# VectorE instead of GpSimd makes the low part of every weight unit

**Profile.** The page is one execution under the profiler, slowest core; times in us unless marked ns, Lnnn a source line. Parts: engine busy times, 40 slices in busy tenths (PEclk is TensorE's granted clock), DMA queues, the critical chain, the costliest instruction groups (busy, mean ns, idle before and its releaser), DMA issues.

```text
span 975.7 us, 12680 instructions; the slowest of 8 cores (963.9 to 975.7 us)
## 1 busy us (share of the span) xinstructions
PE 882.7 (90%) x4732; PEld 746.6 (77%) x4732; DVE 751.5 (77%) x1074; ACT 511.8 (52%) x771; POOL 471.1 (48%) x212
## 2 busy tenths in 40 slices
PE   6899889999889999979988879889897989899996
PEld 4677667887668787768876768788787869899984
DVE  4779987889997888997879868856897684467425
ACT  6475454675544675444646445455453534535474
POOL 3334542334443334442345444544553555778975
PEclk9899999999999999999999989999999999999998
DMA  8432215342214242221253333443253335475652
GB/s 258 144 107 76 76 44 173 108 130 65 81 49 151 80 158 87 65 65 52 80 162 92 125 101 105 123 137 119 88 149 94 100 100 158 130 258 183 189 176 84
DMA packets 39373, 115.17 MB, mean 118 GB/s; under 512 B 3568, under 2 KB 12176, under 8 KB 39312
## 3 DMA queue, kind: packets, MB, share of 16 engines
q1 hardware_dynamic: 28640, 102.79, 34.0%
q10 hardware_dynamic: 10672, 11.57, 4.0%
HBM read 113.27 MB, written 1.08 MB: 117 GB/s over the span
## 4 chain that ended last, share of the span: by engine, by line
DVE 46%; PE 26%; ACT 12%; issue 12%; DMA 2%; ACTq 1%; POOL 0%; DVEq 0%; SPq 0%
DVE conv_out L1123 12%; DVE conv_out L1127 11%; PE bank L1363 7%; PE bank L1365 7%; PE bank L1364 7%; ACT conv_out L817 2%; DVE cs L1252 2%; ACT cbuf L816 2%; DVE xdd L1151 2%; DVE state L1174 1%; DVE xdd_lo L1162 1%; ACT w_hi L728 1%; ACT L823 1%; DVE cbuf L1120 1%; PE bank L1456 1%
## 5 line engine op out<-in xcount | busy, mean ns | idle before, releaser
L687 POOL TENSOR_TENSOR w_lo<-w_raw,w_hi 128x1024 fp32r<-128x1024 f32 x174 | 429.6, 2478 | 397.5 <-ACT w_hi L728 397.3
L1363 PE MATMUL bank<-h_hi,w_hi 128*128 128x512 f32 (+2 forms) x920 | 338.5, 368 | 6.8 <-ACT conv_out L817 4.8
L1365 PE MATMUL bank<-h_hi,w_lo 128*128 128x512 f32 (+2 forms) x920 | 330.5, 359 | 0.0
L1364 PE MATMUL bank<-h_lo,w_hi 128*128 128x512 f32 (+2 forms) x920 | 330.5, 359 | 0.0
L728 ACT ACTIVATE w_hi<-w_raw 128x1024 fp32r<-128x1024 f32 x174 | 182.8, 1056 | 76.9 <-DMA w_raw<-in_units 59.7
L1363 PEld LDWEIGHTS bank<-h_hi,w_hi 128*128 128x128 f32 x920 | 176.0, 191 | 34.5 <-ACT conv_out L817 8.9
L1365 PEld LDWEIGHTS bank<-h_hi,w_lo 128*128 128x128 f32 x920 | 175.7, 191 | 25.9
L1364 PEld LDWEIGHTS bank<-h_lo,w_hi 128*128 128x128 f32 x920 | 176.1, 191 | 22.6
L1123 DVE SCALAR_TENSOR_TENSOR conv_out<-cbuf,par,conv_out 128x512 f32<-128x512 f32 x160 | 138.3, 864 | 51.7 <-ACT conv_out L817 47.2
L823 ACT ACTIVATE conv_out<-conv_out,par 128x512 f32<-128x512 f32 x80 | 57.9, 724 | 186.6 <-DVE conv_out L1127 186.2
L1127 DVE SCALAR_TENSOR_TENSOR conv_out<-cbuf,par,conv_out 128x512 f32<-128x512 f32 x80 | 131.3, 1641 | 0.7
(11 more groups left out here) (234 smaller groups left out, 1300.9 us busy)
## 6 DMA issues: line engine op xcount, KB each, us to landing
w_raw<-in_units SPq DMA_DIRECT2D x174, 512.0 KB, 3.5
xch<-in_x_channels SPq DMA_DIRECT2D x12, 512.0 KB, 9.0
xrows<-in_x ACTq DMA_DIRECT2D x12, 512.0 KB, 5.3
m<-acs_scratch ACTq DMA_DIRECT2D x8, 512.0 KB, 7.5
xin<-in_x SPq DMA_DIRECT2D x4, 512.0 KB, 6.7
mx_raw<-in_w_mix ACTq DMA_DIRECT2D x4, 256.0 KB, 2.7
x<-in_x SPq DMA_DIRECT2D x1, 1024.0 KB, 8.0
out<-y_out SPq DMA_DIRECT2D x2, 512.0 KB, 2.9
```

Source lines behind the costliest of these rows:

```text
L687: pool.tensor_tensor(w_lo[s][:], w_raw[s][:], w_hi[s][:].bitcast(F32), ALU.subtract)\
L1363: pe.matmul(dst, lh, rh, start=start, stop=False)
L1364: pe.matmul(dst, lh, rl, start=False, stop=False)
L1365: return pe.matmul(dst, ll, rh, start=False, stop=stop)
```

**Timings so far.**

| | before |
|---|---|
| time, median of 3 runs | 978.26 us (975.09 to 998.45) |
| the profiled execution, span of its slowest core | 975.7 us |
| TensorE matmul busy | 882.7 us (90%) |
| VectorE busy | 751.5 us (77%) |
| ScalarE busy | 511.8 us (52%) |
| GpSimd busy | 471.1 us (48%) |
| stretch 50 to 325 us: TensorE, VectorE, GpSimd busy; granted clock | 253.99, 242.04, 111.47 us; 0.99 |
| stretch 325 to 540 us: the same | 196.68, 188.07, 88.43 us; 0.98 |
| stretch 540 to 750 us: the same | 186.70, 161.06, 102.34 us; 0.96 |
| stretch 750 to 975 us: the same | 209.17, 130.05, 152.40 us; 0.98 |
| the chain that ended last, by engine | VectorE 46%, TensorE 26%, ScalarE 12% |

**Task.**

```python
h = rms_norm(x, norm_g[i])
proj = h @ w_in[i]
z, xbc, dt_raw, u, z_pool, g_a, g_b = jnp.split(proj, split_idx, axis=-1)
xbc = jax.nn.silu(causal_depthwise_conv(xbc, conv_w[i], conv_b[i]))
...
y_a = ssd_chunked(x_ssm, dt, a_neg, b_ssm, c_ssm)
...
merged = jax.nn.sigmoid(g_a) * (y_a @ w_branch_a[i]) + jax.nn.sigmoid(g_b) * (y_b @ w_branch_b[i])
x = x + merged @ w_out[i]
gate = jax.nn.sigmoid(rms_norm(x, ple_norm_g[i]) @ w_ple_gate[i])
x = x + gate * (p[i] @ w_ple_up[i])
return rms_norm(x, final_g)
```

**Modification.** The subtraction that makes the low part of a weight unit is taken out of GpSimd's list and put into VectorE's, at the same stage of the schedule. The operation, its operands and the semaphores that it waits for and raises stay the same. GpSimd keeps its constants, the low parts of the normalised input (24 operations of 128x512) and two products at the end.

```diff
@@ gpsimd
             for stage in SCHEDULE:
                 kind, args = stage[0], stage[1:]
-                if kind == "split":
-
-                    k, = args
-                    s = k % RING
-                    pool.wait_ge(w_hi_done.sem, w_hi_done.at(*UNITS[k]))
-                    pool.tensor_tensor(w_lo[s][:], w_raw[s][:], w_hi[s][:].bitcast(F32), ALU.subtract)\
-                        .then_inc(w_ready.sem, 1)
-                elif kind == "x_parts":
+                if kind == "x_parts":
@@ vector
             for stage in SCHEDULE:
                 kind, args = stage[0], stage[1:]
-                if kind == "wdt":
+                if kind == "split":
+
+                    k, = args
+                    s = k % RING
+                    dve.wait_ge(w_hi_done.sem, w_hi_done.at(*UNITS[k]))
+                    dve.tensor_tensor(w_lo[s][:], w_raw[s][:], w_hi[s][:].bitcast(F32), ALU.subtract)\
+                        .then_inc(w_ready.sem, 1)
+                elif kind == "wdt":
```

**Forecast.** With VectorE's standing gone, TensorE was taken as the limit, so only its waits could be won: 978 us less 27 for the waits and 7 for everything else gave 944 us, range 926 to 962.

**Outcome.** New time over old: 0.9412, so faster.

The changed kernel takes 920.31 us (median of 4 runs) against 978.83 us of the kernel before on the same chip: a ratio of 0.9412 (95% interval 0.9375 to 0.9449), some 58 us or 5.9% less. Some executions of every kernel here are slower, with a lower granted clock on one die or both: the medians are of all runs, the ratios and intervals of the fast ones alone. The profiled execution has a span of 917.4 us.

The account below looks back on a forecast made before the run.

Parts of the forecast that it names:

- the two engines don't read memory at the same time: State blocks: VectorE's last tap stands until GpSimd's split is done, taking 2.95 us instead of 0.77, about 2.2 us a slot.
- The price of the split on VectorE: Each split added to VectorE's list was taken at 1.33 us, from an operation of 128x1024.
- only its waits can be won: TensorE's waits for the SiLU behind the taps, xdd's low part and a bank ScalarE empties: 15.7 + 6.3 + 4.8 = 26.8 us.
- an estimated 7 us for everything else: Estimated 7 us for faster block boundaries, the clock after short gaps, and stages after 540 us with VectorE behind splits.
- The way to a slower kernel that it named: After 540 us, late splits starve TensorE some 10 us in each of four groups: about 1000 us; slower by over 2%: 0.07.
- the load on VectorE was expected to fall by 0.9 us a slot: State-serving blocks: 2.2 us of standing goes, a 1.33 us split comes; about 0.9 us a slot, some 54 us over 60.

**Why the prediction was wrong.**

**The cause and the direction were right.** The prediction said that VectorE's operations stand behind GpSimd's splits (the 174 subtractions that make the low part of a weight unit), that the change takes this away, and that TensorE is the limit afterwards. The main cause of the measured 58 us is this: VectorE's operations with two operands in SBUF stood until GpSimd's reading operation was done, so VectorE's list filled 363 of the 412 us of the three blocks that serve the state and made TensorE wait. Of VectorE's time there the convolution's taps gave back 57 us and the copies of 3 columns, which stand too, 35 us. Given scratch subtractions on GpSimd that nobody waits for, the changed kernel lost the whole gain (ratio 1.0078 to the kernel before, against 0.9412); with memsets of about the same total time instead it kept it (0.943). With the splits of the state blocks alone on VectorE, 63 of 174, the ratio was 0.9502, and with only the 24 low parts of the input moved there and the splits left on GpSimd, 0.9983.

One phrase of it was too wide: "the two engines don't read memory at the same time". They do where VectorE has one operand in SBUF and the other in a bank of PSUM.

The Trainium skill, in SBUF — State Buffer, section Who interferes with whom, says that a VectorE instruction with two SBUF inputs contends with a GpSimd instruction that reads SBUF and not with one that only writes. The traces agree: the last tap of the convolution took 2.95 us beside a split and 0.74 us beside memsets. The addition of a projection bank to the branch accumulator, which has only one of its operands in SBUF, ran beside splits in 11 of its 12 executions before and took 682 ns on average, and 684 ns after:

```profile
L1245 DVE TENSOR_TENSOR a_acc<-a_acc,bank 128x512 f32<-128x512 f32 x12 | 8.2, 682 | 14.4 <-PE bank L1365 14.4
```

**The price of the split on VectorE was right within a tenth.** The prediction took 1.33 us from an operation of that shape (the product of the decay mask, 128x1024), and 1.22 us was measured; the operation it took had been lengthened by standing itself, and came to 1220 ns after. The Trainium skill, in VectorE: DVE Perf Modes, section The TRN2 errata — SBUF-src ops pay a fixed extra latency per instruction, gives (N+151)/0.96 ns for a float32 tensor_tensor addition, an estimate of 1224 ns for 1024 columns; the subtraction's 1222 ns agrees.

**What failed is the sum: "only its waits can be won", put at 26.8 us, with an estimated 7 us for everything else.** The time came out at 920 us, below the range of 926 to 962. The waits were TensorE's for the SiLU behind the taps, for the low part of xdd (the tile that VectorE scales after the transpose) and for a bank that ScalarE empties, between 50 and 540 us. In the same part of the changed kernel 3.5 us of such waits are left, so that term brought 23 us; the term for everything else was the mis-sized one, and measured 35 us. It is made up of 10.0 us of another wait, 13.8 us of busy time and 11.2 us outside the blocks, read between the same instructions of the two traces:

- Other waits of TensorE. In the state blocks its waits were 29.7 us, of which 10.0 were for the low parts of the input at the three block boundaries. The prediction had left that wait out of the sum and inside the 7. All 29.7 us went, because VectorE, which feeds that chain, was no longer late: with the scratch subtractions 10.8 us of the wait for the low parts came back, and with the memsets, among which the low parts queue just so, none.
- TensorE's busy time. It fell in the blocks from 382.0 to 368.2 us at the same number of matmuls, and the prediction's sum had no term for it but what was left of the 7. Part is the clock: the granted clock over the stretch was 0.98 before, mixing 2.4 GHz with four short spells at 1.2 GHz, each at the end of a stop of TensorE of 1.9 to 3.6 us or just behind it (three of them the waits at the block boundaries), and 1.00 after. These spells lose up to 6.8 us of full-speed work. Of the other 7 us most fits the way busy time is counted: a matmul of 512 columns is shown for 0.39 us but the next starts 0.23 us after it, so each of the 34 stops adds up to 0.16 us of busy time that does no work, 5.4 us. That last part is worked out, not tested.
- The ends. Before the blocks proper 4.1 us came back, between them and the first late state 5.6 us, and after that 5.1 us. Of these 14.8 us, 3.6 are of the three waits in the sum; the prediction had the other 11.2 in the same 7 us. What brought them in each place was not tested.

Together: 43.5 us in the blocks (29.7 idle and 13.8 busy) and 14.8 us outside, 58.3 us.

**The way to a slower kernel that it named didn't happen.** After the blocks, where slots are short and VectorE's list has long runs (decay masks, pooling scans), the splits in that list were to come late and cost some 10 us in each of four groups. The stretch from the first to the last late state took 255.4 us instead of 259.2. With the scratch subtractions on GpSimd, where VectorE has the splits and still stands, it took 268.5 us. VectorE's long runs were long in part because they stood: a pooling scan took 2436 ns before and 718 ns after, so the list had room for the splits. The scan in the kernel before and in the changed one:

```profile
L1252 DVE TENSOR_TENSOR_SCAN cs<-ubuf 128x272 f32<-128x272 f32 x8 | 19.5, 2436 | 20.8 <-ACT ubuf L905 20.8
```

```profile
L1252 DVE TENSOR_TENSOR_SCAN cs<-ubuf 128x272 f32<-128x272 f32 x8 | 5.7, 718 | 0.0
```

**Where the load on VectorE was expected to fall by 0.9 us a slot, it fell less.** The prediction took 2.2 us of standing off each slot, from one slot's last tap, and 54 us over 60 slots. In the blocks VectorE's busy time went from 363.2 to 325.7 us over the 54 splits that lie in that stretch, 0.7 us for each, so 1.9 us of standing. Not every last tap stood: the median of the 80 is 752 ns. That was enough, because the slot that had no gap before (7.55 us from last tap to last tap) took 5.87 us after.

**What to carry to other kernels.**

If GpSimd's elementwise work reads SBUF beside a VectorE that is nearly full, add to its cost all that VectorE stands meanwhile: operations of one shape that sometimes take 0.75 us and sometimes 2.95 us, ending just after a GpSimd operation, are the sign, and moving the work onto the fuller engine can shorten that engine's list. When an engine that feeds TensorE stops being late, count all of TensorE's idle time in the stage as winnable (29.7 us here), and besides it TensorE's busy time above that of the same matmuls at full clock without stops (13.8 us here). Look for the stage where the late engine sets the pace: 63 of 174 operations brought some 49 of 58 us here.

**What the runs showed of the hardware.**

- A copy of 3 columns (12 bytes in each partition) took 0.17 us alone and up to 2.3 us behind a split. It also grew behind memsets (633 against 494 ns on average), which two-operand operations did not: 0.39 us behind one memset of 0.38 us, and 1.46 us behind a low part of the input and the memset after it. The Trainium skill, in SBUF — State Buffer, section Who interferes with whom, says that VectorE contends with GpSimd in its two-port modes, which copies can enter; the longer copies beside memsets agree.
- A pooling scan with both inputs from one SBUF tile stands too: 2436 ns on average in the kernel before, where each of the 8 ran beside a split, 718 ns without.
- VectorE stood for one GpSimd operation at a time. Two GpSimd operations of 1.11 us instead of one of 2.48 us held the last tap for half a microsecond and the next operation for as much, and VectorE's busy time in the blocks rose by 46 us.
- A VectorE that is 88% busy (325.7 of 368.2 us) doesn't hold up a TensorE that is 100% busy; one at 88% by the same count before (363.2 of 411.7 us) did. The busy share alone doesn't tell which of the two it is; the waits do.
- The granted clock of TensorE was 0.51 or 0.52 in four short spells of the state blocks of the kernel before, and 1.00 between them. Each lies at the end of a stop or just behind it: 2.8, 3.6, 1.9 and 3.6 us. In the changed kernel, without stops there, it was 1.00 throughout.
